# Recurrence stage: both roots and norms of a head ahead of the next head's exponentials and keys, and the second mask behind the first eight states

**Profiler page.** One profiled execution on the slowest core, in us unless ns is written; L12 is line 12 of the kernel. 1 busy time (PEld: TensorE's weight loads), 2 busy tenths in 40 slices (PEclk: granted clock), 3 DMA queues, 4 the chain that ended last, 5 costly groups with the idle time before them and its releaser, 6 DMA issues.

```text
span 2140.2 us, 32925 instructions; the slowest of 8 cores (2135.4 to 2140.2 us)
## 1 busy us (share of the span) xinstructions
PE 1958.7 (92%) x11144; PEld 983.2 (46%) x11144; DVE 1065.9 (50%) x1800; ACT 700.1 (33%) x1221; POOL 96.3 (5%) x183
## 2 busy tenths in 40 slices
PE   4999898989998879999995969999999999999994
PEld 3895444444555444444442424444444444444441
DVE  3444656553333444444421355555555555555557
ACT  4553445442444442222210243222222222222223
POOL 2000000000000000000000000000000000000000
PEclk9999999999999989999998979999999999999997
DMA  8541131423211444444358213444444444444433
GB/s 198 139 118 30 31 60 30 72 38 74 44 40 28 85 71 83 78 85 89 60 96 218 39 22 55 84 79 79 83 86 79 80 79 79 80 80 84 85 78 157
DMA packets 28955, 169.91 MB, mean 79 GB/s; under 512 B 3840, under 2 KB 3840, under 8 KB 15104
## 3 DMA queue, kind: packets, MB, share of 16 engines
q0 software_dynamic: 24480, 146.81, 38.0%
q1 hardware_dynamic: 4320, 21.01, 2.7%
HBM read 289.44 MB, written 8.39 MB: 139 GB/s over the span
## 4 chain that ended last, share of the span: by engine, by line
PE 81%; DVE 6%; DMA 5%; issue 4%; ACT 2%; another core or an unknown queue 1%; DVEq 0%; SPq 0%; ACTq 0%; POOL 0%; POOLq 0%
PE psum L752 27%; PE psum L826 20%; PE psum L518 7%; PE psum L503 7%; PE psum L783 5%; PE psum L485 5%; PE psum L513 4%; PE psum L813 3%; DMA arena<-xw 2%; DMA arena<-w_up 1%; DVE arena L1289 1%; DMA arena<-seen 1%; PE psum L655 1%; PE psum L472 1%
## 5 line engine op out<-in xcount | busy, mean ns | idle before, releaser
L752 PE MATMUL psum<-arena 128*128 128x512 bf16 x2688 | 631.3, 382 | 15.0 <-DVE arena L1423 12.6
L826 PE MATMUL psum<-arena 128*128 128x512 bf16 x2048 | 478.0, 380 | 3.9 <-DMA arena<-w_down 3.9
L1544 DVE TENSOR_TENSOR arena<-arena,psum 128x512 f32<-128x512 f32 x512 | 343.6, 686 | 210.2 <-PE psum L826 205.3
L752 PEld LDWEIGHTS psum<-arena 128*128 128x128 bf16 x2688 | 263.9, 98 | 336.5 <-issue 24.3
L826 PEld LDWEIGHTS psum<-arena 128*128 128x128 bf16 x2048 | 200.8, 98 | 247.0 <-issue 6.6
L503 PE MATMUL psum<-arena 128*128 128x512 bf16 x1024 | 239.9, 390 | 0.0
L518 PE MATMUL psum<-arena 128*128 128x512 bf16 x640 | 147.7, 386 | 14.5 <-ACT arena L1033 9.0
L503 PEld LDWEIGHTS psum<-arena 128*128 128x128 bf16 x1024 | 100.2, 100 | 118.0 <-issue 12.5
L813 PE MATMUL psum<-arena 128*128 128x512 bf16 x512 | 117.3, 391 | 25.6 <-DVE arena L1505 23.8
L783 PE MATMUL psum<-arena 128*128 128x512 bf16 x512 | 120.9, 379 | 1.3 <-ACT arena L1044 1.3
L485 PE MATMUL psum<-arena 128*128 128x256 bf16 x1024 | 116.7, 276 | 1.2 <-ACT arena L878 1.2
(11 more groups left out here) (173 smaller groups left out, 1674.4 us busy)
## 6 DMA issues: line engine op xcount, KB each, us to landing
arena<-w_up POOLq DMA_DIRECT2D x32, 1024.0 KB, 12.2
arena<-w_down POOLq DMA_DIRECT2D x64, 512.0 KB, 6.7
arena<-xw POOLq DMA_DIRECT2D x16, 1024.0 KB, 7.9
arena<-w_gate POOLq DMA_DIRECT2D x16, 1024.0 KB, 10.1
arena<-w_rec POOLq DMA_DIRECT2D x8, 1536.0 KB, 12.9
arena<-w_qk POOLq DMA_DIRECT2D x8, 1024.0 KB, 10.2
arena<-w_br POOLq DMA_DIRECT2D x16, 512.0 KB, 7.5
arena<-w_out POOLq DMA_DIRECT2D x4, 2048.0 KB, 27.5
```

Of the source, the lines that this page charges most:

```text
L752: ins = pe.matmul(bank, lhsT=lhs[:, k, :], rhs=rhs[:, k, :], start=first and k == 0, stop=k == 7, skip_group_check=not first)
L826: ins = pe.matmul(B[5 + n % 3], lhsT=hid[fb % 2][:, k, tt * 128:(tt + 1) * 128], rhs=wdn[cg][:, k, :], start=k == 0, stop=k == 3)
L1544: dve.tensor_tensor(out=hv, in0=hv, in1=B[5 + DOWN_AT[fb, tt, cg] % 3], op=ALU.add).then_inc(md.inc("d", fb, tt, cg), 1)
```

**Starting point.**

- median of 3 runs: 2142.36 us (2141.63 to 2145.73)
- profiled execution: 2141.98 us, span of the slowest core 2140.2 us
- spans of the 8 cores: 2135.4 to 2140.2 us
- mean granted clock of the cores: 0.969 to 0.974
- PE busy, of the slowest core: 1958.7 us (92%)
- DVE busy: 1065.9 us (50%)
- ACT busy: 700.1 us (33%)
- chain that ended last: PE 81%, DVE 6%, DMA 5%, issue 4%, ACT 2%

**Computes.**

```python
f = sigmoid(hf); g = lb + (1 - lb) * f; kk = 1 - g
q = silu(hq) * HG_DK ** -0.5
def step(S, inp):                       # chunks of 64 tokens
    qc, kc, vc, gc = inp
    b = cumsum(gc)                      # gc = log g
    o_inter = einsum(qc * exp(b), S)
    scores = einsum(qc, decay, kc); o_intra = einsum(scores, vc)
    S_new = exp(b_last) * S + einsum(kc * exp(b_last - b), vc)
    return S_new, o_inter + o_intra
o = rms_norm(o, hg_norm_w) * silu(hg)   # per head
```

**Modification.** On ACT the root of the second half comes ahead of the two exponentials of the next head, not behind them. On DVE the norm of the second half comes ahead of `keys`, not behind it. Also on DVE the mask of the second half comes behind the first eight states. The same instructions run, with the same operands.

```diff
@@ ScalarE
                     if h >= 0:
                         squares(h, 1)
                         root(h, 0)
+                        root(h, 1)
                     if n < 8:
                         act.wait_ge(*rd.at("bb", n))
                         if n:
                             act.wait_ge(*rd.at("qt", n - 1))
                         act.activation(out=EB, in_=RB[:, 0:1024], func=AF.Exp).then_inc(ra.inc("eb", n), 1)
                         act.activation(out=LG, in_=RB[:, 0:1024], func=AF.Exp, scale=-1.0).then_inc(ra.inc("en", n), 1)
-                    if h >= 0:
-                        root(h, 1)
                     act.preload_act_table_set("exp_and_others")
@@ VectorE
                     if h >= 0:
                         masked(h, 0)
+                        for c in range(8):
+                            state(h, c)
                         masked(h, 1)
-                        for c in range(15):
+                        for c in range(8, 15):
                             state(h, c)
@@ VectorE
                     if h >= 0:
                         normed(h, 0)
+                        normed(h, 1)
                     if n < 8:
                         keys(n)
-                    if h >= 0:
-                        normed(h, 1)
-                    if n < 8:
                         gated(n)
```

**Forecast.** The prediction took TensorE to bound the kernel and the recurrence. Its terms, 22 us for the large wait plus 2 for the state updates less 1 for new waits, made 23 us: 2119.5 us, between 2115 and 2126.

**Outcome.** Change in run time: -1.6%.

The kernel after the change takes 2108.3 us against 2143.8 us before, measured beside it: a ratio of 0.9836, 95% interval 0.982 to 0.9853. The profiled execution has a span of 2105.5 us against 2140.2. One of the four executions after the change, with a die at a granted clock of 0.86, took 2348.7 us and is left out of the ratio; the other three took 2107.4 to 2109.0 us.

The account below looks back on a forecast made before the run.

Parts of the forecast that it names:

- Which wait goes: Ahead of the key transposes: second half's norm reads its bank at 406.6, before chain 6 ends; whole 3.1 us wait goes, seven times.
- What the delayed exponentials and keys cost: Copy of the transposed keys ends near chain 7's end: new wait of 0 to 0.5 us a head, up to 3 in all.
- The rival that the prediction named: Delayed exponentials, keys and copy hold up next head's chain 0 by over 3 us; time near 2143 us; 0.04 within 0.2%.
- The mask: Later state updates, 4.7 us in seven waits: one mask less ahead of the states saves some 0.3 us a head, or 2 us.
- The term for the large wait: Ahead of the key transposes: seven waits, 22.2 us in all, for the second half's norm; all go, saving 22 us.

**Why the prediction was right in its direction and too small in its size.**

**The main cause.** TensorE runs eight chains of 16 matmuls for each head, and in seven heads it stood idle between the seventh chain and the transposes of the keys that come ahead of the eighth. The change removes this idle time: 22.2 us in seven waits before, none after. That is 22 of the 35 us. Another 10 us is TensorE's clock: behind six of those seven waits the granted clock fell, and the next chain of 16 matmuls took 5.0 to 5.3 us in place of 3.62, with the granted clock at 0.57 to 0.58 over four microseconds of two of them and at 0.50 in the middle of one (1.2 GHz). The 1024 chain matmuls of the recurrence took 239.9 us before and 230.6 after. With the idle time of the old order filled by 98 needless matmuls, and the order of all other engines left as it was, the chains took 230.6 us and the kernel 10 to 11 us less. With the idle time put into the new order by one more wait, the kernel lost 30 us, 22.1 of idle time and 8.0 of slower chains. Another 2.0 us are shorter waits of the later state updates, and 0.7 us of new waits go off: 33.7 us in all, where the spans differ by 34.7.

**Which wait goes.** The prediction said that the second half's norm would have read its bank before the seventh chain ends, so that the whole wait goes in all seven heads. Right: in the head read after the change the first instruction of the norm ended at 381.34 us and the transposes started at 381.71, and no wait for it is left in any head. It needed both moves. With only VectorE's norm moved the waits were still 13.5 us, since the root came behind ScalarE's exponentials, and the kernel gained 19 us. The root moved alone was not run; in the kernel before the norm started as the keys ended, at 409.3 us, when its root had been done since 407.88, so it would have stayed behind the keys.

**What the delayed exponentials and keys cost.** Forecast: new waits of 0 to 0.5 us a head, at most 3 us in all, taken as 1. Measured: 0.7 us in four waits, ahead of the products of the transposed keys behind the eighth chain. This term was right. The rival that the prediction named, a delay that holds up the next head by over 3 us, did not occur.

**The mask.** Forecast 2 us from moving it behind the first eight states; the wait of the later updates fell from 5.2 to 3.2 us. With this move alone the kernel was 5 us faster, 0.9979 of before with an interval of 0.9968 to 0.9989. Shorter waits are 1.9 us of that; the rest, 0.5 to 5 us by the interval, stays open.

**The step that failed.** The term for the large wait was mis-sized. The sum priced the idle time at its own length, 3.1 us times seven, let the matmuls on either side keep theirs, and so put the clock at nothing: 22 us where 22.2 + 10.2 = 32.4 us went. A wait cost 22.2 / 7 = 3.2 us of idle time and on average 10.2 / 7 = 1.5 us of slow clock behind it. All was worked out from one head, whose chain behind the wait took 3.62 us at a granted clock of 1.00: it was the one exception of the seven on that core. The other six would have shown the slow chains. The page before had a sign of it too. These matmuls had a mean of 390 ns where other groups of the same shape had 379 and 382 (a difference of 8 to 11 ns, times 1024 that is 8 to 11 us). The granted clock of the stretch from 180 to 470 us, which holds the recurrence, was 0.96, and 1.00 after the change. From the page before:

```profile
L752 PE MATMUL psum<-arena 128*128 128x512 bf16 x2688 | 631.3, 382 | 15.0 <-DVE arena L1423 12.6
...
L503 PE MATMUL psum<-arena 128*128 128x512 bf16 x1024 | 239.9, 390 | 0.0
...
L513 PE MATMUL psum<-arena 128*128 128x512 bf16 x384 | 86.0, 379 | 3.5 <-DVE arena L1264 1.3
```

The trace of the kernel before shows that the clock falls behind idle time and returns within the next chain: behind 3.13 us of idle time the granted clock was 0.50 from 375 to 377 us and 1.00 again from 378 us, with TensorE busy all the while. The Trainium skill, "TensorE: Matmul & The Clock Gate", Part 1: The HAM clock gate, says that the throttled state is the default, that activity releases it, and that there are two levels, 1.2 and 2.4 GHz. The trace agrees on the two levels and on the release. The longest chain matmul took 634 ns before, and the longest after, where no such idle time is left, took 390 ns.

**What to carry to other kernels.**

Before pricing a wait of TensorE, compare the matmuls behind it with the same group's median in every repetition: here 3.2 us of idle time cost 4.6 us. A group whose mean lies above that of its shape elsewhere, and a granted clock below 1 in a stretch with regular short waits, are the sign. Where such a wait cannot be removed, matmuls without use in it can give back the clock's part: here 14 of them in each wait gave 10 to 11 us. Where an in-order engine holds up another one's bank, find each instruction in front of the release on every engine of the chain: here the root on one and the norm on another both had to move.

**What the runs showed of the hardware.**

The same idle time does not always have the same effect. In the kernel before, on one core, waits of 3.13 us were followed by chains of 5.30 us in three heads and of 3.62 us in another. With the wait put into the new order, one chain behind 3.41 us of idle time ran at 3.62 us, while one behind 3.06 us took 5.30.

Counted over the profiled executions on all eight cores, the chain was slow behind none of 48 waits of 1.82 to 1.90 us, behind 2 of 8 waits of 2.23 to 2.24 us, and behind 125 of 168 waits of 3.00 to 3.49 us (the kernel before, the one with the wait put back, and the one with the mask alone moved). One of the two slow chains behind 2.24 us took 5.14 us, with a granted clock of 0.69 in that stretch. What decides it from one wait to the next is not shown.

The Trainium skill, "TensorE: Matmul & The Clock Gate", Part 1: The HAM clock gate, says that the number of slow matmuls at the start of one and the same kernel varies from run to run. These traces show the like within one execution, from head to head and from core to core.
